# Sample attention: keys turned by VectorE in 32x32 blocks, value slots with 2 KB runs

## The edit

Keys are no longer turned by TensorE. VectorE turns each slot in place, 128x2048 at a time, in 32x32 blocks; TensorE scores the slot itself, in products over 32 rows (32 of the 64 elements of a head) with the queries laid out to match, in two turns. Scores come out with one page block to a bank, so ScalarE takes them in two operations a slot in place of four. A slot of keys is released after scoring, not after turning. A value slot now holds eight pages of one sequence (it was four of each of two), each page on every eighth partition in runs of 2 KB (it was every fourth, 1 KB).

```diff
-        qz = part(arena, BQ, NSEQ, BH, 32)
-        keyT = [part(arena, XR + 1024 + 2048 * n, 4, 512) for n in range(2)]
+        qz = part(arena, BQ, NSEQ, 2, 2, 32)
+        kz = part(arena, BQ + 1024, 2, 2, NSMP)
...
             keys = ring[slot].rearrange("p (n q c) -> p n q c", n=2, q=4)
-            vals = ring[slot].rearrange("p (n h c) -> p n h c", n=2, h=BH)
+            vals = ring[slot].rearrange("p (h c) -> p h c", h=BH)
             for n in range(2):
-                j = (2 * p + n) * 16 + 4 * c
+                j = (2 * p + n) * 16 + 4 * c if kind == "k" else (2 * p + c // 2) * 16 + 8 * (c % 2) + 4 * n
                 _ins, pgs = nc.values_load_multi_w_load_instructions(
                     pages[0:1, j:j + 4], engines=[mybir.EngineType.SP], min_val=0, max_val=cache.shape[1] - 1,
                     skip_runtime_bounds_check_because="the table is clamped to the pool's pages on VectorE")
@@ -364,7 +363,7 @@
                     if kind == "k":
                         eng.dma_start(keys[:, n, q], page.rearrange("o h (i r) d -> (o h i) (r d)", r=8)).then_inc(fill[slot], 16)
                     else:
-                        eng.dma_start(vals[q:P:4, n], page.rearrange("o h (i r) d -> i (o h) (r d)", r=4)).then_inc(fill[slot], 16)
+                        eng.dma_start(vals[4 * n + q:P:8], page.rearrange("o h (i r) d -> i (o h) (r d)", r=8)).then_inc(fill[slot], 16)
...
-            def take_keys(s_, n):
-                for hp in range(2):
-                    act.wait_ge(key_mm, 7 * s_ + 4 * n + (0, 2)[hp] + 1)
-                    if s_:
-                        act.wait_ge(qks, s_)
-                    act.activation(keyT[n][:, hp], ps[hp][:, :], ACT.Copy).then_inc(keyA, 1)
-
...
+            def half_of(p, half):
+                return S[p % 2][:, 2 * half:2 * half + 2].rearrange("p c r x -> p (c r) x")
+
             def block_of(p, b):
-                return S[p % 2][:, b // 2].rearrange("p r (i b g) -> p b r i g", b=2, g=2)[:, b % 2]
+                return half_of(p, b // 4).rearrange("p r (i b g) -> p b r i g", b=4, g=2)[:, b % 4]
 
             def take_scores(p, c):
-                act.wait_ge(qks, 4 * p + c + 1)
+                act.wait_ge(qks, 8 * p + 2 * c + 2)
                 for k in range(2):
-                    for a in range(2):
-                        at = 8 * a + 2 * c + k
-                        act.activation(S[p % 2][:, c, a::2].rearrange("p r (i b g) -> p b g r i", b=2, g=2)[:, k],
-                                       ps[4 + 2 * a + c % 2][:, 0:256].rearrange("p (b g r i) -> p b g r i", r=2, b=2, g=2)[:, k],
-                                       ACT.Copy,
-                                       accum_out=bs16[p % 2][:, at:at + 1])
+                    at = 2 * c + k
+                    act.activation(half_of(p, c // 2).rearrange("p r (i b g) -> p b g r i", b=4, g=2)[:, at % 4],
+                                   ps[4 + 2 * k + c % 2][:, 0:256].rearrange("p (g r i) -> p g r i", g=2, r=8),
+                                   ACT.Copy, accum_out=bs8[p % 2][:, at:at + 1])
                     act.drain().then_inc(ss_ev, 1)
...
                     for c in range(4):
-                        take_keys(4 * p + c, 0)
-                        if c:
-                            take_scores(p, c - 1)
-                        take_keys(4 * p + c, 1)
                         if p and c >= 2:
                             exps(p - 1, 4 * c - 8, 4 * c - 4)
-                    take_scores(p, 3)
+                        take_scores(p, c)
...
-            def turn_keys(p, c):
-                s_ = 4 * p + c
-                if c == 0 and p >= 2:
-                    free_banks(4 * (p - 1))
-                slot, f, _u = where[("k", p, c)]
-                pe.wait_ge(fill[slot], f)
-                keys = ring[slot].rearrange("p (n q c) -> p n q c", n=2, q=4)
-                for n in range(2):
-                    for hp in (0, 2, 1, 3):
-                        if s_ or n:
-                            pe.wait_ge((keyA, keyD)[hp // 2], 4 * s_ + 2 * n + hp % 2 - 1)
-                        for hi in range(2):
-                            for lo in range(2):
-                                ins = TR(ps[hp][:, 256 * lo + hi:256 * lo + 256:2],
-                                         keys[:, n, hp, P * (2 * hi + lo):P * (2 * hi + lo + 1)], ident)
-                        if n == 0 or hp < 3:
-                            ins.then_inc(key_mm, 1)
-                ins.then_inc(used[slot], 1)
-
             def score(p, c):
-                s_ = 4 * p + c
-                pe.wait_ge(keyA, 4 * s_ + 4)
-                pe.wait_ge(keyD, 4 * s_ + 4)
+                s_, slot = 4 * p + c, where[("k", p, c)][0]
+                pe.wait_ge(key_t, 2 * s_ + 2)
                 if s_ >= 2:
                     pe.wait_ge(ss_ev, 2 * (s_ - 1))
                 if c == 0 and p:
@@ -1237,38 +1206,43 @@
                     pe.wait_ge(accA, p - 1)
                 if c == 1 and p >= 2:
                     pe.wait_ge(accD, p - 1)
-                for h4 in range(4):
-                    for a in range(2):
-                        for n in range(2):
-                            for hh in range(2):
-                                h, r0, rr = 4 * hh + h4, 32 * (2 * n + hh), slice(64 * a, 64 * a + 64)
-                                ins = MM(ps[4 + 2 * a + c % 2][r0:r0 + 32, 0:256], qz[rr, 2 * p + n, h, :],
-                                         keyT[n][rr].rearrange("p q (r c) -> p (q r) c", r=2)[:, :, 32 * h:32 * h + 32],
-                                         start=(h4 == 0), stop=(h4 == 3), skip_group_check=True)
-                ins.then_inc(qks, 1)
+                keys = ring[slot].rearrange("p (n q r d j) -> p n q r d j", n=2, q=4, r=8, d=2)
+                for turn in range(2):
+                    if turn:
+                        pe.wait_ge(qks, 2 * s_ + 1)
+                    for hh in range(2):
+                        for dc in range(2):
+                            for n in range(2):
+                                for b in range(4):
+                                    k, rr, r0 = (b + turn) % 2, slice(32 * b, 32 * b + 32), 32 * (2 * n + b // 2)
+                                    ins = MM(ps[4 + 2 * k + c % 2][r0:r0 + 32, 0:256], qz[rr, 2 * p + n, hh, dc, :],
+                                             keys[rr, n, 2 * k:2 * k + 2, :, dc, 16 * hh:16 * hh + 16].rearrange("p q r j -> p (q r) j"),
+                                             start=(turn + hh + dc == 0), stop=(turn + hh + dc == 3), skip_group_check=True)
+                    ins.then_inc(qks, 1)
...
             def key_phase(p):
                 for c in range(4):
-                    turn_keys(p, c)
+                    score(p, c)
+                    pe.wait_ge(qks, 8 * p + 2 * c + 2)
+                    pe.sem_inc(used[where[("k", p, c)][0]], 1)
                     if c == 0 and p >= 2:
                         pe.wait_ge(ss_ev, 8 * p)
                         fold_outputs(ps[5])
-                    score(p, c)
                 pe.wait_ge(ss_ev, 2 * (4 * p + 3))
...
-                if p == 3:
-                    free_banks(12)
+                if p:
+                    free_banks(4 * p)
...
-                    pe.wait_ge((sTA, sTD)[c % 2], 2 * p + c // 2 + 1)
+                    n, half = c // 2, c % 2
+                    pe.wait_ge(sTA, 2 * p + half + 1)
+                    pe.wait_ge(sTD, 2 * p + half + 1)
                     slot, f, _u = where[("v", p, c)]
                     pe.wait_ge(fill[slot], f)
-                    vals = ring[slot].rearrange("p (n h c) -> p n h c", n=2, h=BH)
-                    for n in range(2):
+                    vals = ring[slot].rearrange("p (h a c) -> p h a c", h=BH, a=2)
+                    for a in range(2):
                         for h in range(BH):
                             r0, e = 32 * (h % 4), 2 * n + h // 4
                             ins = MM(ps[6 + n][r0:r0 + 32, 256 * (e % 2):256 * (e % 2) + 256],
-                                     PT[:, c, n * BH + h].rearrange("p r t -> p (r t)"), vals[:, n, h, :], start=(c == 0 and h < 4), stop=False, skip_group_check=True)
+                                     PT[:, 2 * half + a, n * BH + h].rearrange("p r t -> p (r t)"), vals[:, h, a, :],
+                                     start=(half == 0 and a == 0 and h < 4), stop=False, skip_group_check=True)
                     ins.then_inc(used[slot], 1)
...
-            v.memset(arena[:, BQ:BQ + 2048], 0.0)
-            v.drain()
-            for half in range(2):
-                for h in range(BH):
-                    src, dst = slice(64 * (h % 2), 64 * (h % 2) + 64), slice(64 * half, 64 * half + 64)
-                    CP(qz[dst, :, h, 8 * (h % 4):8 * (h % 4) + TS], qT[src, h // 2, SEQ:T].rearrange("p (n t) -> p n t", t=TS))
+            v.memset(arena[:, BQ:BQ + 1024], 0.0)
+            v.drain()
+            for b in range(4):
```

(55 more changed lines are left out.)

## The program it belongs to

```python
PAST_LEN, PAGE_SIZE, B_HEADS, B_HEAD_DIM, MOBA_BLOCK, MOBA_TOPK = 2048, 128, 8, 64, 256, 3

def _moba_sample(q, k_new, v_new, cache_k, cache_v, page_table):
    ...
    blk_mean = page_mean[page_table[:, :n_full * ppb]].reshape(n, n_full, ppb, h, dh).mean(axis=2)
    blk_score = jnp.einsum('nhtd,nbhd->nhtb', qf, blk_mean)
    _, idx = lax.top_k(blk_score, k_sel)
    ...
    ks = cache_k[phys, hi]...   # the keys of the chosen blocks
    scores.append(jnp.einsum('nhtd,nhtkd->nhtk', qf, ks))
    ...
    p = jax.nn.softmax(jnp.concatenate(scores, axis=-1), axis=-1)
    # weighted sum of the values, chosen blocks and the new rows
```

## The kernel as it stood

| | us |
|---|---|
| time, median of 3 runs (1578.8 to 1579.78) | 1579.08 |
| time of the profiled execution | 1577.52 |
| its span in the profile | 1575.7 |
| TensorE busy (matmul) | 1435.0 |
| VectorE busy | 461.9 |
| ScalarE busy | 385.0 |
| first key transpose starts, last starts | 476.2, 667.0 |
| first value product starts, last starts | 538.5, 737.5 |

### Profiler output for the unedited kernel

How to read it: one execution, slowest core, us unless ns; L and a number is a source line. 1 busy time by engine, 2 the same in 40 slices (tenths; PEclk the granted TensorE clock), 3 DMA queues, 4 the chain that set the end, 5 groups by cost and what they waited for, 6 DMA issues and landing times. The chain is left out here.

```text
span 1575.7 us, 39099 instructions
## 1 busy us (share of the span) xinstructions
PE 1435.0 (91%) x16225; PEld 929.3 (59%) x16225; DVE 461.9 (29%) x1045; ACT 385.0 (24%) x933; POOL 275.5 (17%) x352
## 2 busy tenths in 40 slices
PE   3899999977787898899999967999999999999995
PEld 2675555564566676667775554555555555555552
DVE  1102675654574442431112253111111111111113
ACT  3112325431434524440001231111111111111113
POOL 0000323631012000000100001222222222222223
PEclk8899999985899999999999988999999999999997
DMA  9774111123009988886210065999999999999934
GB/s 337 286 267 161 54 54 54 54 81 87 7 14 276 302 302 266 258 281 238 70 54 0 27 278 221 372 383 382 371 359 372 382 389 381 387 395 373 370 150 180
DMA packets 129009, 365.37 MB, mean 232 GB/s; under 512 B 13899, under 2 KB 55117, under 8 KB 119894
## 3 DMA queue, kind: packets, MB, share of 16 engines
q1 hardware_dynamic: 116278, 342.41, 58.7%
q0 software_dynamic: 12640, 21.71, 4.9%
HBM read 358.53 MB, written 22.41 MB: 242 GB/s over the span
## 5 line engine op out<-in xcount | busy, mean ns | idle before, releaser
L1476 PE MATMUL bank<-arena 128*32 128x256 f32 x6336 | 356.5, 381 | 1.3 <-DVE arena L2132 0.8
L1476 PEld LDWEIGHTS bank<-arena 128*32 128x32 f32 x6336 | 203.3, 110 | 136.6 <-issue 3.6
L1496 PE MATMUL bank<-arena 128*32 128x256 f32 x3168 | 184.6, 381 | 0.0
L1021 PE MATMUL bank<-arena 128*128 128x512 f32 x320 | 141.2, 595 | 0.0
L1496 PEld LDWEIGHTS bank<-arena 128*32 128x32 f32 x3168 | 96.2, 110 | 64.4
L606 POOL DMA_INDIRECT y_rows<-arena,cur_s x99 | 98.6, 996 | 76.1 <-issue 47.7
L908 ACT ACTIVATE arena<-bank 128x128 f32<-128x128 f32 x99 | 27.5, 278 | 325.9 <-PE bank L1476 325.9
L2147 DVE COPY arena<-bank 128x128 f32<-128x128 f32 x99 | 28.9, 292 | 257.4 <-PE bank L1484 257.4
L1021 PEld LDWEIGHTS bank<-arena 128*128 128x128 f32 x320 | 59.4, 190 | 68.5 <-issue 67.9
L2141 DVE TENSOR_TENSOR arena<-arena,bank 128x128 f32<-128x128 f32 x99 | 28.1, 284 | 239.1 <-ACT arena L908 239.1
L516 POOL TENSOR_TENSOR arena<-arena 128x512 f32<-128x512 f32 (+1 forms) x28 | 44.2, 1582 | 199.3 <-ACT arena L690 197.9
(11 more groups left out here) (352 smaller groups left out, 1825.7 us busy)
## 6 DMA issues: line engine op xcount, KB each, us to landing
arena<-in_w_gate_dram SPq DMA_DIRECT2D x33, 2048.0 KB, 8.0
arena<-in_w_up_dram SPq DMA_DIRECT2D x33, 2048.0 KB, 13.2
arena<-in_w_down_dram SPq DMA_DIRECT2D x33, 2048.0 KB, 13.2
arena<-in_cache_k_dram SPq DMA_DIRECT2D x128, 256.0 KB, 4.0
arena<-in_cache_v_dram SPq DMA_DIRECT2D x128, 256.0 KB, 3.7
arena<-in_w_ada_dram SPq DMA_DIRECT2D x12, 2048.0 KB, 11.4
arena<-in_w_in_dram SPq DMA_DIRECT2D x9, 2048.0 KB, 9.2
arena<-in_w_in_dram SPq DMA_DIRECT2D x16, 256.0 KB, 5.6
```

The lines of the kernel that those rows point to most:

```text
L1021: ins = MM(ps[in_bank[u]][0:rows(v), :], hT[:, k, v * P:v * P + rows(v)], w[:, k, :], start=(k == 0), stop=(k == KD - 1))
L1476: ins = MM(ps[2 + q % 2][ROWS * m:ROWS * m + ROWS, 0:256], xgT[par][:, k, ROWS * q:ROWS * q + ROWS], w[:, :, k, P * m:P * m + P], start=(k ...
L1496: ins = MM(ps[6 + q % 2][ROWS * m:ROWS * m + ROWS, 0:256], hid[q][:, ROWS * k:ROWS * k + ROWS], w[:, k, DQ * m:DQ * m + DQ], start=(k == 0 ...
```

## Forecast, written ahead of the run

Key phases were taken as bound by a tight round of TensorE, VectorE and ScalarE, the first two also running against the DMA engines. Terms +10 -8 +6 = +8 us gave a predicted 1586 us, range 1570 to 1600.

## Timing with the edit

The kernel now needs 1.7% more time.

The changed kernel takes 1606.2 us, the median of 4 runs (1600.65 to 1610.12), against 1578.94 us (1577.63 to 1579.78) for the kernel before: a ratio of 1.0171, 95% interval 1.0138 to 1.0204. That is 27 us slower, more than three times the loss that was forecast and outside the range of 1570 to 1600 us.

The account below looks back on a forecast made before the run.

Parts of the forecast that it names:

- The score products stay 1024 in number: In the sample attention's key slots, TensorE's score products were to stay at 1024, near 2 us a slot.
- The 2 KB value runs I price at nothing: In the value phases, the new 2 KB runs were to cost nothing, since TensorE bounds those phases.
- The turns: On VectorE in the key phases, 32 block transposes of 128x2048: 2.2 us each, 4.4 us a slot, 70 us in all.
- Phases three and four lose about 5 us each: In the third and fourth key phases, VectorE's serial work was to cost about 5 us each, together 10; third 33 against 28.
- The first two phases give back 8 us: First two key phases and the value phase behind them lose transposes but run against the DMA engines: only 8 us back.
- The clock: TensorE, busy a third of a key phase, was to lose its clock, priced at 6 us over the stage.
- rival of quicker turns: VectorE turns 2048 elements in 1.3 us, saving 25 us or so over four key phases, near 1567 us; faster given 0.25.

## Review

### Why the prediction was wrong

**What set the outcome.** The change lost 27 us (1606.2 against 1578.9), and the cause is two costs together: keys turned on VectorE and then scored with twice as many products, and value slots that load slowly. With the new keys alone and the value slots as before the kernel took 1590.9 us (11 us more than before); with the new value slots alone 1586.7 us (7 us more); with both 1606.2 us. Put back as they were, the keys return 19 us and the value slots 15 us. The keys cost more by the medians both ways, but within the spread of the runs. The two returns add up to more than the loss, since some 9 us (give or take 7) exist only where both are there. On every eighth partition a value slot loads at about 215 GB/s where keys load at about 380, and it keeps the DMA engines full; the key phases, now with twice as many products for scores, then stand still within a slot's products. Over the stage TensorE stood 11.2 us for nothing that the profile names ("issue"), against 1.3 before, 1.0 with the keys alone and 0 with half of the score products.

**"The score products stay 1024 in number": this step failed first.** The forecast took each key slot to need as many score products as before, near 2 us of them. A head has 64 elements, and keys turned in 32x32 blocks lie with 32 of them on a band of partitions, so each product sums over 32 rows and there are twice as many. The trace has 2048 entries, 76.5 us busy, where there were 1024 and 31.4. The loops of the new code give 64 products a slot, and the profile of the old kernel 64 entries a slot, which look alike; but those were two entries for each of 32 products. Loops must be compared with loops and entries with entries. The entries run some 32 ns apart either way (128 in 4.03 us, 64 in 1.96), so here a product over half the rows costs as much as a whole one. With half of them left out the kernel took 1590.7 us, 15 us less than the changed one. In each of the last two key phases 2.7 to 3.0 us of it were not stalls; that is the products' time less what the lower clock took back, since the remaining 64 entries of a slot mostly took as long as 128 had (4.04 against 4.03 us, granted clock 0.50).

**"The 2 KB value runs I price at nothing": this step failed as badly.** The argument was that TensorE bounds the value phases, so transfers do not matter. It did not ask on which partitions the runs land, nor what else stands in the queue. Alone the new value slots cost 7 us; in the one traced execution, 14 us longer than that of before, the last value phase waited 5.1 us for gate weights queued behind the values, and its next matmuls then ran at the lower clock (6.99 us in place of 4.15). In the changed kernel that wait is missing, and the slow values show in the stalls of the key phases and in value phases behind them that start at the lower clock. The rates were 280 to 320 GB/s before, about 215 on every eighth partition, 127 to 131 with the same pages on sixteen adjacent partitions. The length of the runs is not the cause: keys come in runs of 2 KB too, at about 380. The Trainium skill, SBUF — State Buffer, Door 1: The DMA port swizzle, says that bits 2 to 4 and bit 6 of the partition number pick one of 16 ports: every fourth partition reaches all of them, every eighth 8, sixteen adjacent ones 4. The traces agree in order and roughly in size; the last step was less than a halving (215 to some 130, not to 108). Over all eight pages of a slot both halves of the partitions are in use; taking the pages in turn from either half brought only 244 GB/s, so it is the partitions of one transfer that count here, for the most part, and not those of the slot.

**The turns: sized right, in part by luck.** I took 2.2 us for one, at one element a nanosecond; it is 2.28, and 71.3 us for all against 70. But no row gave that speed: the copies, 512 columns in 691 ns, give 2.8 us for 2048, and the strided reduction took 3.9. That they stand in series with VectorE's choice of blocks is right as well: with turns cut to almost nothing, which leaves most keys unturned, the kernel took 1587.9 us, and less the stalls the last two key phases would, by an estimate, have been 9 to 12 us shorter each.

**"Phases three and four lose about 5 us each": met in one of them, on wrong readings.** The third key phase took 39.5 us against 34.3, a loss of 5.1, the fourth 43.0 against 34.4, a loss of 8.7; 3.6 us of the latter are one stall. With the keys alone they were 38.0 and 37.5, losses of 3.7 and 3.1. The forecast had 33 against 28 us. Its window of 28 us starts 6.3 us into the phase, and it took all 16 copies off VectorE's busy time there, where 12 lie in the window, so VectorE's other work was 9.0 us and not 6.2. The doubled products were missing from its sum as well. That the differences came out near 5 us all the same is luck in part: most of a phase is VectorE's chain, under which TensorE's products partly hide.

**"The first two phases give back 8 us": next to nothing came back.** The first value phase started 5.1 us later (up to 3 us of them from ahead of the stage), and 0.9 us earlier with the keys alone. The 8 us would have needed VectorE to run ahead through both phases. But at the boundary between them it stands 7.4 us for TensorE's last score products, since its list takes the new tokens' scores before the next keys, and then TensorE stands 5.6 us for the first turn.

**The clock: right in kind, too low in size.** I priced TensorE's lower clock at 6 us. TensorE's idle times of 4 us and more were followed by stretches with 0.50 to 0.78 of the clock granted; the first slot of a phase then took 5.6 to 6.3 us in place of 4.03, and the value phases began at the lower clock behind the stalls, their 16 transposes 3.6 us in place of 1.9. The first three value phases became 2.9, 4.8 and 2.1 us longer, with 1.7 us of a stall in the second: 8 us from the value phases alone, before what the key phases lost. With the keys alone, where the stalls are missing, these transposes took 3.1 us at the first value phase and 1.9 at all others. Stalls are not the only way to such a start: with half of the products left out there were none, and the transposes still took 3.3 to 3.5 us in the first three.

**The sums.** The terms of the forecast, +8 us on 1579, give 1587 and not quite the 1586 that was said; its rival of quicker turns, 25 us less, would be near 1561 and not 1567. Neither slip bears on the outcome.

**What stays open.** That "issue" is TensorE waiting for its instructions, which come by DMA too (the page's queue q8 has 67 packets of kind "instruction", 62 before), is argued, not shown: the stalls stand at nearly the same places in the instruction stream in four kernels, they are all but missing where either the doubled products or the slow values are left out (0 and 1.0 us), and with the same turns and products they grow with the time that the values hold the DMA engines (1.0 us with the old values, 7.3 at 244 GB/s, 11.2 at 215, 44.9 at 130). The number of such packets does not tell the kernels apart: between 470 and 740 us it is 28 with the old values and 26 in the changed kernel, so it would have to be their delay, and no row shows one packet's delay. With the turns cut short "issue" was 26.5 us at the same 215 GB/s, though that kernel was 18 us faster than the changed one: part of it takes the place of other waits, so it is not a cost to be added up. Why pages issued in turn from both halves did not run faster than 244 GB/s was not tried further. Halving the products was not tried without the slow values. The kernel with sixteen adjacent partitions ran once.

### What to carry to other kernels

Before moving a layout from one engine to another, count the instructions that it makes on each engine, in code against code: here half the contraction rows meant twice the products at the same price each. Price a transfer by the partitions it lands on as well as by its run, and look at what waits behind it in its queue, even where another engine bounds the phase. And run each part of a two-part change alone: here the parts alone come to 19 of the 27 us, and the rest, as far as the spread lets it be told, arises only where both are there.

### What the runs showed of the hardware

- A DMA of 2 KB runs to sixteen partitions ran at some 215 GB/s on every eighth partition and 127 to 131 on sixteen adjacent ones, with the DMA engines' share above 1.0 in both: a full share did not tell the rate.
- TensorE stood 3.9 us, and up to 7.3 us, between two products of one slot with nothing named but "issue", both times while value transfers filled the DMA engines (224 and some 130 GB/s).
- VectorE turned 128x2048 float32 in 32x32 blocks, in place, in 2.28 us on average (eight in a row in 17.66 us), about 1.1 ns a column.
- The profile's entries for products of 32x32 tiles over 256 columns came some 32 ns apart (128 in 4.03 us), and those of 64x32 tiles no closer (64 in 1.96 us).
- With half of those products left out TensorE was granted 0.50 of its clock in most slots of the key phases, and 64 entries took the 4.04 us that 128 had taken at 1.00.
